# Turning keys and tokens by VectorE blocks and a DRAM scratch instead of TensorE transposes

### What does this kernel compute?

```python
def shared_kv(x, kv_norm, w_kv):
    kv = rms_norm(x, kv_norm) @ w_kv
    k, v = jnp.split(kv, 2, axis=-1)
    k = k.reshape(B, S, 2 * DIFF_HEADS, DIFF_HEAD_DIM).transpose(0, 2, 1, 3)
    v = v.reshape(B, S, DIFF_HEADS, 2 * DIFF_HEAD_DIM).transpose(0, 2, 1, 3)
    return k, v
...
        if layer == N_A_LAYERS - 1:
            k_sh, v_sh = shared_kv(x, kv_norm, w_kv)
...
        h = swiglu(rms_norm(x, g[0]), w_ffn_in[layer, 0], w_ffn_out[layer, 0])
        x = x + 0.5 * rms_norm(h, g[1])
...
        s = jnp.einsum('bhqd,bhkd->bhqk', qi, k_sh).astype(jnp.float32)
```

### What does the change do?

VectorE turns `x` (and later the keys) in blocks of 32x32 into the scratch area `blocks`. SyncE stores it to a DRAM scratch in four transfers and loads it back in four, in runs of 32 elements, which puts the blocks in place. For `x` this is done between the loads of the KV slots 6 and 7 (counted from 0), and VectorE then multiplies the gain in. The keys are stored after the fourth load of F2 and loaded after F2's last load. The transposes of keys, and those of `x` for F2, leave TensorE. `xF` lies in the area in which the turned keys come to lie later.

```diff
@@ -126,7 +126,7 @@
 
 def psum_units(u):
 
-    return u + 1 - (4 if u >= 4 * T["HC"] else 0)
+    return u + 1 - 4 * sum(u >= 4 * T[q] for q in ("F2", "HC"))
 
 
 def scaled_units(u):
@@ -201,6 +201,10 @@
         kT = area(11776, 8, 256)
         v_sh = area(9728, TILES, D)
         kn = area(3072, TILES, D)
+        blocks = area(5632, 4, 512)
+        xF = area(11776, 8, 256)
+        x_bounce, k_bounce = (nc.dram_tensor(f"{n}_bounce", (4, P, 512), F32, kind="Internal").ap()
+                              for n in ("x", "k"))
 
         qn = area(2048, TILES, D)
         qT = area(4096, 8, 256)
@@ -317,8 +321,13 @@
         f_root = sem("f_root")
         f_gained = sem("f_gained")
         kv_copied = sem("kv_copied")
-        kt_in_psum = sem("kt_in_psum")
-        kt_ready = sem("kt_ready")
+        x_blocks_turned = sem("x_blocks_turned")
+        x_bounced = sem("x_bounced")
+        xf_landed = sem("xf_landed")
+        xf_scaled = sem("xf_scaled")
+        k_blocks_turned = sem("k_blocks_turned")
+        k_bounced = sem("k_bounced")
+        kt_landed = sem("kt_landed")
 
         def pair(c, t):
 
@@ -482,7 +491,37 @@
                 for view, src in halves:
                     sp.dma_start(view, src).then_inc(raw_landed[slot.raw], 16)
 
-            def ffn(name, w_in, w_out):
+            def store_blocks(bounce, stored):
+
+                for i in range(4):
+                    sp.dma_start(bounce[i].rearrange("(j b) n -> b j n", j=4), blocks[32 * i:32 * i + 32]
+                                 ).then_inc(stored, 16)
+
+            def load_turned(turned, bounce, landed):
+
+                for i in range(4):
+                    sp.dma_start(turned.rearrange("p k (t n) -> p (k t) n", t=2)[:, :, 32 * i:32 * i + 32],
+                                 bounce[i].rearrange("c (n a) -> c n a", a=32)).then_inc(landed, 16)
+
+            def turn_x():
+
+                sp.wait_ge(x_blocks_turned, 2)
+                store_blocks(x_bounce, x_bounced)
+                sp.wait_ge(x_bounced, 64)
+                load_turned(xF, x_bounce, xf_landed)
+
+            def store_keys():
+
+                sp.wait_ge(k_blocks_turned, 2)
+                store_blocks(k_bounce, k_bounced)
+
+            def load_keys():
+
+                sp.wait_ge(k_bounced, 64)
+                sp.wait_ge(t_lo_ready, 4 * T["F2"] + 4)
+                load_turned(kT, k_bounce, kt_landed)
+
+            def ffn(name, w_in, w_out, amid=None):
                 up_src = w_in.rearrange("(k p) c -> p k c", p=P)
                 down_src = w_out.rearrange("(f p) c -> p f c", p=P)
 
@@ -501,6 +540,8 @@
                 up(0, At(s0 + 1), 1)
                 up(1, At(s0 + 2), 0)
                 up(1, At(s0 + 3), 1)
+                if amid:
+                    amid()
                 down(0, At(s0 + 4))
                 with sp.Fori(0, (NIT - 3) // 2) as i:
                     for d in (0, 1):
@@ -514,7 +555,7 @@
                 down(NIT - 2, a.plus(2))
                 down(NIT - 1, a.plus(3))
 
-            def linear(s0, w, cols, halves_first=False):
+            def linear(s0, w, cols, halves_first=False, after={}):
 
                 src = w.rearrange("(k p) c -> p k c", p=P)
                 order = [(c, j) for c in cols for j in range(2)]
@@ -525,6 +566,8 @@
                     dst = w_raw[:, slot.raw, :].rearrange("p (k c) -> p k c", k=4)
                     load(slot, [(dst[:, 2 * k:2 * k + 2, :],
                                  src[:, 4 * j + 2 * k:4 * j + 2 * k + 2, col:col + 512]) for k in range(2)])
+                    if i in after:
+                        after[i]()
 
             def ple(name, w_proj, w_gate):
                 slot = At(S[name])
@@ -539,8 +582,9 @@
             linear(S["MO"], A["mlstm_w_out"][0], both)
             ffn("F1", A["w_ffn_in"][0, 1], A["w_ffn_out"][0, 1])
             ple("P0", A["w_ple_proj"][0], A["w_ple_gate"][0])
-            linear(S["KV"], A["w_kv"], [512 * c for c in range(4)])
-            ffn("F2", A["w_ffn_in"][1, 0], A["w_ffn_out"][1, 0])
+            linear(S["KV"], A["w_kv"], [512 * c for c in range(4)], after={6: turn_x})
+            ffn("F2", A["w_ffn_in"][1, 0], A["w_ffn_out"][1, 0], amid=store_keys)
+            load_keys()
             linear(S["DQ"], A["diff_w_q"][0], both)
             linear(S["DO"], A["diff_w_out"][0], both, halves_first=True)
             ffn("F3", A["w_ffn_in"][1, 1], A["w_ffn_out"][1, 1])
@@ -650,6 +694,11 @@
                     u = 4 * T[q] + 2 * t + half
                     hi = xT_hi[:, 4 * half:4 * half + 4, tok(t)]
                     b = t_bank(q, t, half).rearrange("p (k c) -> p k c", k=4)
+                    if q == "F2":
+                        act.wait_ge((tile0_used, slot_used)[t], S["F2"])
+                        act.wait_ge(xf_scaled, half + 1)
+                        nc.scalar.copy(hi, xF[:, 4 * half:4 * half + 4, tok(t)]).then_inc(t_hi_ready, 1)
+                        continue
                     if q in GAIN:
                         act.wait_ge(t_scaled, scaled_units(u))
                         nc.scalar.copy(hi, b).then_inc(t_hi_ready, 1)
@@ -1164,14 +1213,8 @@
                           ).then_inc(d_landed, 16)
             act.dma_start(subln, A["diff_subln"].rearrange("o d -> d o")).then_inc(d_landed, 16)
             ahead(At(S["KV"] + 4))
-            for w in range(4):
-                act.wait_ge(kt_in_psum, w + 1)
-                nc.scalar.copy(kT[:, 4 * (w % 2):4 * (w % 2) + 4, tok(w // 2)],
-                               acc[:, w % 2, 0:512].rearrange("p (k c) -> p k c", k=4)
-                               ).then_inc(kt_ready, 1)
-                if w == 1:
-                    ahead(At(S["KV"] + 5))
-                    p_hi(1)
+            ahead(At(S["KV"] + 5))
+            p_hi(1)
             ahead(At(S["KV"] + 6))
             t_hi("F2", 0)
             ahead(At(S["KV"] + 7))
@@ -1236,7 +1279,10 @@
                     half = u % 2
                     dve.wait_ge(t_hi_ready, u + 1)
                     to = (slice(4 * half, 4 * half + 4), tok(t))
-                    b = t_bank(q, t, half).rearrange("p (k c) -> p k c", k=4)
+                    if q == "F2":
+                        b = xF[:, 4 * half:4 * half + 4, tok(t)]
+                    else:
+                        b = t_bank(q, t, half).rearrange("p (k c) -> p k c", k=4)
                     hi = xT_hi[:, to[0], to[1]].bitcast(F32)
                     if q in T_FACTOR:
                         factor = subln if q == "DO" else T_FACTOR[q]
@@ -1246,7 +1292,7 @@
                         v.tensor_tensor(xT_lo[:, to[0], to[1]], b, hi, ALU.subtract).then_inc(t_lo_ready, 1)
 
                 for half in halves:
-                    if q not in GAIN:
+                    if q not in GAIN or q == "F2":
                         break
                     scale(4 * T[q] + 2 * t + half)
                 if amid:
@@ -1303,6 +1349,8 @@
             def ffn(name, gain_no, following):
                 f, m, s0 = FFN_NO[name], PRE[name], S[name]
                 def take_row():
+                    if name == "F2":
+                        dve.wait_ge(k_bounced, 64)
                     dve.wait_ge(rs_row_in_psum, f + 1)
                     v.tensor_copy(rs_row, tb[:, 1, 0:2 * P]).then_inc(rs_row_ready, 1)
 
@@ -1903,10 +1951,28 @@
             ffn("F1", 4, "P0")
             ple("P0", 0, 5, "KV")
 
+            def turn_blocks(src, t, turned):
+                to = blocks.rearrange("p j (k t a) -> p j t k a", t=2, a=32)[:, :, t]
+                v.transpose(to.rearrange("p j k a -> p k j a"),
+                            src[:, t, :].rearrange("p (k j b) -> p k j b", j=4, b=32)).then_inc(turned, 1)
+
+            dve.wait_ge(x_ready, x_count(POST["P0"], 1, 1))
+            for t in range(TILES):
+                turn_blocks(x, t, x_blocks_turned)
             dve.wait_ge(rstd_ready, 2 * PRE["KV"] + 2)
             for g, dst in enumerate((kn, v_sh)):
                 if g:
+                    dve.wait_ge(kv_copied, 4)
+                    dve.wait_ge(x_bounced, 64)
+                    for t in range(TILES):
+                        turn_blocks(kn, t, k_blocks_turned)
                     p_lo(1)
+                    dve.wait_ge(xf_landed, 64)
+                    for half in range(2):
+                        xk = xF[:, 4 * half:4 * half + 4, :]
+                        g0 = GAIN["F2"] + 4 * half
+                        v.tensor_tensor(xk, xk, gcol[:, g0:g0 + 4].unsqueeze(2).broadcast_to([P, 4, 256]), ALU.mult
+                                        ).then_inc(xf_scaled, 1)
                 for t in range(TILES):
                     for c in (2 * g, 2 * g + 1):
                         dve.wait_ge((tile0_used, slot_used)[t], S["KV"] + 2 * c + 2)
@@ -2118,11 +2184,10 @@
                     if name == "F0":
                         turn_gains(2)
                         turn_p(0)
-                    elif name != "F2":
```

(28 more changed lines are left out.)

### What did one profiled run look like?

How to read it: one execution, slowest core, us unless ns; L and a number is a source line. 1 busy time by engine, 2 the same in 40 slices (tenths; PEclk the granted TensorE clock), 3 DMA queues, 4 the chain that set the end, 5 groups by cost and what they waited for, 6 DMA issues and landing times.

```text
span 1370.5 us, 19729 instructions
## 1 busy us (share of the span) xinstructions
PE 1356.3 (99%) x6803; PEld 1128.5 (82%) x6803; DVE 608.3 (44%) x1554; ACT 663.4 (48%) x773; POOL 1134.5 (83%) x913
## 2 busy tenths in 40 slices
PE   8999999999999999999999999999999999999997
PEld 6888888888888888888888778888888888888886
DVE  6233344654333366323333885333356135762224
ACT  6444444556444455544443675444446344554531
POOL 6999977849999969899998549999969977679882
PEclk9999999999999999999999999999999999999999
DMA  8666654537665546666555426655545644447540
GB/s 272 215 204 206 202 184 147 185 100 229 204 194 184 189 164 203 193 196 203 184 185 187 140 84 202 215 184 184 186 167 187 206 160 154 132 151 239 185 169 31
DMA packets 160960, 246.98 MB, mean 180 GB/s; under 512 B 8924, under 2 KB 99844, under 8 KB 160772
## 3 DMA queue, kind: packets, MB, share of 16 engines
q1 hardware_dynamic: 158612, 239.42, 53.9%
q10 hardware_dynamic: 2288, 6.75, 1.4%
HBM read 245.10 MB, written 1.05 MB: 180 GB/s over the span
## 4 chain that ended last, share of the span: by engine, by line
PE 91%; DVE 3%; POOL 2%; DMA 1%; ACT 1%; issue 1%; SPq 0%; ACTq 0%; DVEq 0%; POOLq 0%
PE gu L2072 8%; PE tb L2072 8%; PE acc L1984 8%; PE acc L1985 8%; PE acc L1987 8%; PE acc L2019 6%; PE acc L2022 6%; PE acc L2027 6%; PE gu L1984 5%; PE gu L1985 5%; PE tb L2078 4%; PE gu L2078 4%; PE gu L1987 3%; PE gu L1992 2%; POOL w_lo L590 2%; DMA w_raw<-in_w_ffn_in 1%
## 5 line engine op out<-in xcount | busy, mean ns | idle before, releaser
L590 POOL TENSOR_TENSOR w_lo<-w_raw,w_hi 128x512 fp32r<-128x512 f32 x896 | 1129.5, 1307 | 209.0 <-ACT w_hi L623 209.0
L623 ACT CAST w_hi<-w_raw 128x2048 fp32r<-128x2048 f32 x225 | 427.9, 1910 | 135.4 <-DMA w_raw<-in_w_ffn_in 33.8
L2072 PE MATMUL gu<-xT,w_hi 128*128 128x512 f32 x512 | 202.4, 395 | 0.3 <-DVE hE_lo L1333 0.3
L2072 PE MATMUL tb<-xT,w_hi 128*128 128x512 f32 x512 | 202.3, 395 | 0.0
L1984 PE MATMUL acc<-w_hi,xT 128*128 128x512 f32 x496 | 198.2, 400 | 0.0
L1985 PE MATMUL acc<-w_lo,xT 128*128 128x512 f32 x496 | 193.1, 389 | 0.0
L1987 PE MATMUL acc<-w_hi,xT 128*128 128x512 f32 x468 | 182.7, 390 | 0.0
L1315 DVE TENSOR_TENSOR arena<-gu,arena 128x256 f32<-128x256 f32 x64 | 27.2, 424 | 300.7 <-PE gu L2072 300.7
L2078 PE MATMUL tb<-xT,w_lo 128*128 128x256 f32 x512 | 140.3, 280 | 0.0
L2078 PE MATMUL gu<-xT,w_lo 128*128 128x256 f32 x512 | 139.8, 279 | 0.0
L1984 PE MATMUL gu<-w_hi,xT 128*128 128x512 f32 x312 | 123.7, 396 | 1.1 <-ACT xT L655 1.1
(11 more groups left out here) (373 smaller groups left out, 2060.2 us busy)
## 6 DMA issues: line engine op xcount, KB each, us to landing
w_raw<-in_w_ffn_in SPq DMA_DIRECT2D x176, 512.0 KB, 4.6
w_raw<-in_w_ffn_out SPq DMA_DIRECT2D x88, 512.0 KB, 4.2
w_raw<-in_w_in SPq DMA_DIRECT2D x80, 512.0 KB, 4.5
w_raw<-in_mlstm_w_in SPq DMA_DIRECT2D x24, 512.0 KB, 4.4
w_raw<-in_w_ple_gate SPq DMA_DIRECT2D x16, 512.0 KB, 4.4
w_raw<-in_w_kv SPq DMA_DIRECT2D x16, 512.0 KB, 4.3
w_raw<-in_mlstm_w_out SPq DMA_DIRECT2D x8, 512.0 KB, 4.4
w_raw<-in_diff_w_q SPq DMA_DIRECT2D x8, 512.0 KB, 4.1
```

The lines of the kernel that those rows point to most:

```text
L590: ins = pool.tensor_tensor(w_lo[:, slot.spl, cols], w_raw[:, slot.raw, cols], w_hi[:, slot.spl, cols].bitcast(F32), ALU.subtract)
L623: nc.scalar.copy(w_hi[:, slot.spl, :], w_raw[:, slot.raw, :]).then_inc(hi_ready, 1)
L2072: return mm(pair_of(j), w_hi[:, slot.spl, at:at + P], xT[:, 4 * half + k, :, :].rearrange("p a c -> p (a c)"), start=(half == 0 and k == 0 ...
```

### How long did it take before?

| What | before |
|---|---|
| median time, us | 1373.62 |
| span of the profiled execution, us | 1370.5 |
| TensorE busy (matmul) | 1356.3 us, 99% |
| GpSimd busy | 1134.5 us, 83% |
| ScalarE busy | 663.4 us, 48% |
| VectorE busy | 608.3 us, 44% |
| TensorE share of the chain that ended last | 91% |
| ScalarE cast of one weight slot, mean | 1910 ns |
| GpSimd subtraction, quarter of a slot, mean | 1307 ns (1291 ns from 525 to 590 us) |
| VectorE multiply of 128x1024 at 525.51 us (L1424) | 1233 ns |
| transfers on the load queue | 239.42 MB, 53.9% of 16 engines' span |

### Faster or slower?

The edit cost 1.1% of the run time.

The changed kernel takes 1388.97 us (median of 4 runs, 1387.67 to 1389.51) against 1373.6 us before in the same comparison: ratio 1.0109, 95% interval 1.0097 to 1.0121, so 15.4 us slower.

A forecast was written before the change was run, and what follows sets the result against it. The prediction took TensorE's own order of work to bound the kernel where the change acts. Sum: 1373.6 - 3.5 (transposes) + 21 (wait for the eighth slot) + 3 (keys), about 1394 us, range 1381 to 1413.

The forecast's parts named there:

- The gain: On TensorE's chain of waits: four groups of eight transposes, 16 of keys and 16 of tokens, come off, 4 x 0.87 = 3.5 us.
- SyncE starts the stores: Between the stage's seventh and eighth load: VectorE starts turning at 541.92 us, two turns of 1.2 us, SyncE moves at about 544.3.
- Stores and the wait for them: On SyncE after the turning: one MB of stores and the wait take about 5 us, to 550.
- The load back in 128-byte pieces: On SyncE ahead of the eighth slot: 8,192 pieces, eight times the gate weights' 1,024 that took 5.8 us; estimated 10 to 20 us.
- from issue to cast: Eighth weight slot behind the load back: 4.3 us of transfer, before 1.9 us of cast and 5.0 us of subtraction.
- The low part ready: Eighth slot's low part, made by GpSimd: ready at 571 to 581 us instead of 551.
- a wait of 16 to 26 us: TensorE wants the eighth slot's low part at 555 us and stands 16 to 26 us; 21 in the sum.
- The keys, 0 to 5 us: Keys come back in small pieces ahead of the query weights; the loads' lead hides most: 0 to 5 us, 3 in the sum.

### Why was the prediction right, and where a term was off?

Main cause of the measured outcome: the tokens' trip through DRAM stands in SyncE's program ahead of the eighth weight load of the key/value stage, behind a stop for VectorE. The load is issued at 556.8 us instead of by 537.0, and TensorE stands 16.8 us for what hangs on it. With the stop kept and the token transfers left out TensorE waited 3.3 us and the kernel took 1374.4 us, level with before; with stop and trip one load later it took 1381.1 us; with the whole change 1389.0 us. The forecast was 1394 us, 1381 to 1413, slower with a chance of 0.92.

- The gain, 4 groups of eight transposes at 0.87 us each, 3.5 us: right. With only the keys taken off TensorE, the stage between two fixed transposes shrank from 50.77 to 49.00 us, which is two groups. With all four gone the bill of the stage (-3.5, +16.8 for the wait, +1.8 for the clock) comes to 15.1 us where 15.3 were measured.
- SyncE starts the stores at about 544.3 us, after two turns of 1.2 us on VectorE: right. The turns took 2.37 us together and the stores began at 545.3, in an execution that ran 1.1 us late throughout. The Trainium skill, "VectorE: DVE Perf Modes", section "The three transpose paths", says that VectorE's transpose gives "32×32 blocks only" and not a full 128x128. The kernel accordingly turns 32x32 blocks and needs the trip to put them in place.
- Stores and the wait for them about 5 us: 6.2 measured.
- The load back in 128-byte pieces, estimated at 10 to 20 us from the 1,024 pieces of the gate weights: this is the term that was mis-sized. What held back the eighth slot was the time that SyncE took to issue the pieces, 5.3 us, and with the same megabyte in whole rows in 1.8; whole rows shortened TensorE's wait by only 3.6 us, from 16.8 to 13.2. The row it was taken from, 5.8 us for 1,024 pieces, was mostly the time of any transfer in that queue (512 KB of ordinary weights took 4.3), so it could not be multiplied by the number of pieces. The two issues of the eighth slot behind it took 2.7 us instead of 0.9 behind whole rows, and the slot then 5.5 us to land, so that from issue to cast it took 7.7 us where 4.3 had been put in. The cast began at 564.5 us; the forecast's terms put it at 564 to 574.
- The low part ready at 571 to 581 and a wait of 16 to 26 us: 571.5 and 16.8, both at the low end, for the reason above.
- Not in the prediction: the releaser that came last was the load of `p`, which ScalarE issues behind the cast of that slot. It set the end of the wait, 1.1 us behind the low part. With that load issued ahead of the casts, TensorE waited 15.6 us for the low part instead and the kernel took 1386.6 us, so it was a second effect of one cause. The `p` load needed 7.6 us in a stretch in which 277 GB/s flowed, and 2.8 us where it was issued ahead of the casts, with SyncE's loads standing still. The Trainium skill, "DMA: Bandwidth & Descriptors", section "Issuing engines are not separate DMA queues", says that transfers issued by different engines run on the same 16 DMA engines and interleave. The two times of the `p` load, which stands on ScalarE's queue, agree with that.
- Not in the prediction: the clock. After 16.8 us of standing still TensorE ran the four transposes and the first seven products at the lower level, 1.8 us in all. The Trainium skill, "TensorE: Matmul & The Clock Gate", section "Wait — 56ns, not 53.3ns?", gives for back-to-back products of 512 columns 426.7 ns start to start at 1.2 GHz and 215.7 ns at 2.4. The trace agrees at the lower level (0.43 us) and is 5% above at the upper (0.227 us).
- The keys, 0 to 5 us with 3 in the sum: nothing. They are stored and loaded behind F2's loads; from F2's first hidden transposes to the end both kernels take 784.6 us. SyncE's queue in the changed kernel at the end of F2:

```profile
735.70 7.36 SPq L503 DMA_DIRECT2D arena<-k_bounce  x4
743.11 15.30 SPq L492 DMA_DIRECT2D w_raw<-in_diff_w_q  x8
```

  Here 7.4 us stand ahead of the query weights just as 5.3 stood ahead of the eighth slot. No stop for a computed value came before them, and in the kernel before SyncE issued nothing for 4.2 us at this place (719.2 to 723.4 us). So the query loads, through at 758.4 us instead of 740.8, were only some 1.2 us later than the 16.5 by which everything was late, and their lead hid that. With the keys alone turned in this way and the tokens left on TensorE, the kernel took 1370.4 us, 3.9 less than the one before beside it.

So the mechanism and the direction held: the weight load behind the trip is late by more than its lead, and TensorE stands for it. The number is partly luck. With 5.3 us for the load back and all else as forecast the sum would have been, as an estimate from the forecast's own terms, about 1384 us; what brought it to 1389 were terms that the forecast had smaller or not at all (stores 1.2 us more, the eighth slot from issue to cast 3.4 more, the `p` load 1.1, the clock 1.8), less the keys' 3 us.

### What carries over to other kernels?

Before a transfer that must wait for a computed value is put into the queue that also issues the weight loads, compare stop plus trip with the lead of the next load over its use: here the stop alone used up the lead of 5.5 us and cost 3.3 us of waiting, and the trip behind it added the other 13.5. Where the same kind of trip sat behind the loads and far ahead of its use, as with the keys, it cost nothing and the removed TensorE work was gain. When a wait moves to another releaser and hardly gets shorter, as it did with the `p` load issued early (16.8 to 15.6 us), look for what holds back both.

### What did the runs show that was not expected?

- Four transfers, each of 2,048 pieces of 128 bytes, took 5.3 us together to issue and each a median of 5.3 us to land; the 5.8 us of the gate weights' 1,024 pieces times eight would have said 46 us.
- VectorE's multiply with both operands in SBUF took 2.1 us for 128x1024 (4.28 us for two in the changed kernel, 4.31 with the trip one load later, but 3.45 with the `p` load issued early), while the multiply of the same size with one operand in PSUM took 1.23 us. GpSimd was busy with its subtractions in SBUF beside all of them. Why the times differ was not tested.
- Idle stretches of 3.3, 6.9 and 16.8 us all left the next five to eight products at 0.43 us of spacing, a surcharge on the wait. An idle stretch of 1.8 us, with the trip one load later, left them at 0.23. With the stop alone, 3.3 us of waiting and the slower products lengthened the stage from 50.77 to 52.18 us although 3.5 us of transposes had left it.
